# Dilated q/k projected as half-features, dilation 16 first, divisions per group, gate stores on SyncE

### What does this kernel compute?

```python
h = rmsnorm(x, g_mix)                                   # (B, 4096, 1024)
qa, ka, va, qb, kb, vb, fl, qm = split(h @ w_in)        # qa/ka: 3 groups x 4 heads x 64
# mixer A: for each group (window, dilation) in ((128,1), (512,4), (2048,16))
qa = partial_rope(rmsnorm_per_head(qa, g_qA), cos, sin) # rotary on features 0..15 of 64
ka = partial_rope(rmsnorm_per_head(ka, g_kA), cos, sin)
o_g, lse_g = banded attention of each residue class     # 128 keys back within the class
ya = sum_g softmax(lse)_g * o_g                         # = sum of numerators / sum of denominators
# mixer B: 8 heads of causal attention with forget gates  -> yb
# mixer M: 4 heads of cross attention on 256 memory tokens -> ym
gates = sigmoid(h @ w_gate + b_gate)                    # 3 x 1024
x = x + (g0*(ya @ w_a) + g1*(yb @ w_b) + g2*(ym @ w_m)) @ w_out
x = x + relu(rmsnorm(x) @ w_up)**2 @ w_down
```

### What does the change do?

- The columns of `w_in` for the dilated q/k are reordered on their way in, so that one chunk of 128 holds features 0 to 31 of four heads and the next one features 32 to 63 of the same heads. `proj_dil` takes both chunks for 512 tokens as one item: 48 items instead of 96. Both squared sums are added in one bank by a block matrix of 32, and one Ln, one Exp serve both. Only the first half is rotated; the second half is written to its staging tile by the norm's own VectorE operation, with the dilation's stride. Each finished group (q or k, four heads) is stored to `qksc` in eight pieces of 32 partitions, after its last item, from staging tiles that alternate from group to group.
- The dilations run in the order 16, 4, 1, in the projection and in the attention. The division of 512 tokens is queued as soon as its part of the last group (dilation 1) is complete. What is left is done before the forgetting attention begins.
- The gates are stored from SyncE's queue instead of GpSimd's, and from 8 buffers instead of 4.

```diff
-    for g in range(3):
+    for g in (2, 1, 0):
         groups.append((OFF_QA + g * 256, [2 * g, 2 * g + 1], GC_QA, DIL[g][1], bones, 1.0 / 64))
         groups.append((OFF_KA + g * 256, [6 + 2 * g, 7 + 2 * g], GC_KA, DIL[g][1], bones, 1.0 / 64))
...
+    def proj_dil(qbanks, ssb, rotbanks):
...
+        st2 = [[at(kb + 8 * s, T, n=NTG) for s in range(2)] for kb in (64, 181)]
+        items = [(n, tg) for n in range(6) for tg in range(NTG)]
...
+        def half(i, s, k0, k1):
...
+            bk = qbanks[(2 * i + s) % 4]
+            for kc in range(k0, k1):
+                MM(banks[bk][:, :], wq[n % 2][:, kc, s * 128:(s + 1) * 128], hT[:, kc, tg * 512:(tg + 1) * 512], kc == 0,
+                   kc == 7, [r_wq[n % 2]] + hT_reads(tg * 512, tg * 512 + 512), [rb[bk]])
...
+        def norm(i):
...
+            for s in range(2):
+                MM(banks[ssb][:, :], bones32, tm["sq%d" % s], s == 0, s == 1, [tm["r_sq%d" % s], r_cb], [rb[ssb]])
+            ACT(tm["rstd"], banks[ssb][:, :], AF.Ln, [rb[ssb], r_g], [tm["r_rstd"]], scale=1.0 / 64, bias=eps)
+            ACT(tm["rstd"], tm["rstd"], AF.Exp, [tm["r_rstd"]], [tm["r_rstd"]], scale=-0.5)
+            b0, b1 = qbanks[(2 * i) % 4], qbanks[(2 * i + 1) % 4]
+            STT(tm["qn"], banks[b0][:, :], gcols[:, gc:gc + 1], tm["rstd"], ALU.mult, ALU.mult,
+                [rb[b0], tm["r_rstd"], r_g], [tm["r_qn"]])
+            w = 512 // d
+            sg, r_sg = st2[n % 2][1]
+            dv = sg.rearrange("p (r n) -> p r n", r=d)[:, :, tg * w:(tg + 1) * w]
+            STT(dv, banks[b1][:, :].rearrange("p (n r) -> p r n", r=d), gcols[:, gc + 1:gc + 2],
+                tm["rstd"].rearrange("p (n r) -> p r n", r=d), ALU.mult, ALU.mult,
+                [rb[b1], tm["r_rstd"], r_g], [r_sg[tg]])
...
+            if tg == NTG - 1:
+                for s in (1, 0):
+                    sg, r_sg = st2[n % 2][s]
+                    for h in range(4):
+                        ch = groups[n][1][h // 2]
+                        o = (h % 2) * 64 + s * 32
+                        P.dma(qksc[ch, o:o + 32, :], sg[h * 32:h * 32 + 32, :], reads=list(r_sg),
+                              writes=[r_qkp[ch][(h % 2) * 2 + s]])
+
+        for i in range(ni + 2):
+            half(i, 0, 0, 4)
+            yield 4
+            rope(i - 2)
+            norm(i - 1)
+            yield 3
+            half(i, 0, 4, 8)
+            square(i, 0)
+            yield 4
+            half(i, 1, 0, 8)
+            square(i, 1)
+            yield 8
...
-            if k % 3 == 2 and q4 == 7:
-                finals.extend(mk_final(k // 3, c) for c in range(NTG))
+            if k % 3 == 2:
+                finals.append(mk_final(k // 3, q4))
...
-                    P.dma(gsc[tg, c, :, br, :], o, reads=[r_o], writes=[r_gsc[tg][c][br]], eng="pool")
+                    P.dma(gsc[tg, c, :, br, :], o, reads=[r_o], writes=[r_gsc[tg][c][br]])
...
-            if len(dil_finals) and u < 96:
+            if dil_finals:
                 dil_finals.pop(0)()
...
+    while dil_finals:
+        dil_finals.pop(0)()
...
     fx = fox_heads(0, 7)
-    run((take(fx, 24), 24), (fin(), 8))
-    run((rest(fx), 7 * 144 - 24), (gt, 768), (mem_attn(), 128), (wprep(), 16))
+    run((rest(fx), 7 * 144), (gt, 768), (mem_attn(), 128), (wprep(), 16))
...
+    w = shared["w_in"].copy()
+    qk = w[:, 0:1536].reshape(D, 6, 4, 2, 32).transpose(0, 1, 3, 2, 4)
+    w[:, 0:1536] = qk.reshape(D, 1536)
+    shared["w_in"] = w
```

More of the change, by code:

```diff
@@ L197, in _consts @@
     ones = np.ones((128, 128), np.float32)
+    b32 = np.kron(np.eye(4, dtype=np.float32), np.ones((32, 32), np.float32))
     rot = np.zeros((128, 128), np.float32)
-    for hb in (0, 64):
+    for hb in (0, 32, 64, 96):
         for e in range(8):
@@ L207, in _consts @@
     mask4 = np.concatenate([mcur, mprev, mcur, mprev], axis=1)
-    cb = np.concatenate([ident, bones, ones, rot, mask4], axis=1).astype(bf)
+    cb = np.concatenate([ident, bones, ones, rot, mask4, b32], axis=1).astype(bf)
     inv_freq = (500000.0 ** (-(np.arange(0, 16, 2, dtype=np.float32) / np.float32(16)))).astype(np.float32)
@@ L218, in _consts @@
     return cb, np.stack([ctab, stab])
-C_ID, C_BONES, C_ONES, C_ROT, C_MASK = 0, 128, 256, 384, 512
+C_ID, C_BONES, C_ONES, C_ROT, C_MASK, C_B32 = 0, 128, 256, 384, 512, 1024
 def run(*streams):
@@ L289, in build @@
     w_down_d = din("w_down", [4096, D])
-    cb_d = din("cb", [128, 1024], BF16)
-    gpk_d = din("gpk", [128, 64])
+    cb_d = din("cb", [128, 1152], BF16)
+    gpk_d = din("gpk", [128, 72])
     tabs_d = din("tabs", [2, 128, T])
@@ L307, in sbt @@
         return st.enter_context(nc.sbuf_tensor(name, list(shape), dt))
-    cb = sbt("cb_sb", [128, 1024], BF16)
+    cb = sbt("cb_sb", [128, 1152], BF16)
     r_cb = R("cb")
-    gcols = sbt("gcols", [128, 96])
+    gcols = sbt("gcols", [128, 104])
     r_g = R("gcols")
@@ L341, in build @@
     mask4 = cb[:, C_MASK:C_MASK + 512]
+    bones32 = cb[:, C_B32:C_B32 + 128]
     P.dma(cb[:], cb_d, writes=[r_cb])
     GC_GMIX, GC_GMLP, GC_GMEM = 0, 8, 16
-    GC_QA, GC_KA, GC_QB, GC_KB, GC_QM, GC_KM = 24, 25, 26, 27, 28, 29
-    GC_EPS = 30
+    GC_QA, GC_KA, GC_QB, GC_KB, GC_QM, GC_KM = 24, 26, 28, 29, 30, 31
+    GC_EPS = 72
     GC_BGATE = 32
@@ L350, in build @@
     GC_RAW = 57
-    GC_HBG = 64
+    GC_HBG = 76
     def load_params():
-        P.dma(gcols[:, 0:64], gpk_d, writes=[r_g], eng="act")
+        P.dma(gcols[:, 0:72], gpk_d, writes=[r_g], eng="act")
         def gscale(dst, src, s, n=1):
@@ L358, in load_params @@
         MEMSET("dve", gcols[:, GC_EPS:GC_EPS + 1], EPS, [r_g])
[L359 to L364, removed]
+        gscale(GC_QA, GC_RAW + 0, 0.125, 2)
+        gscale(GC_KA, GC_RAW + 2, 1.0, 2)
+        gscale(GC_QB, GC_RAW + 4, 0.125)
+        gscale(GC_KB, GC_RAW + 5, 1.0)
+        gscale(GC_QM, GC_RAW + 6, 128.0 ** -0.5)
+        gscale(GC_KM, GC_RAW + 7, 1.0)
         gscale(GC_HBG, GC_BGATE, 0.5, 24)
@@ L516, in build @@
     r_qk = [R() for _ in range(24)]
+    r_qkp = [[R() for _ in range(4)] for _ in range(12)]
     groups = []
-    for g in range(3):
+    for g in (2, 1, 0):
         groups.append((OFF_QA + g * 256, [2 * g, 2 * g + 1], GC_QA, DIL[g][1], bones, 1.0 / 64))
@@ L540, in build @@
     phase_a()
-    stg, r_stg = zip(*[at(181 + 8 * i, T, n=NTG) for i in range(2)])
     KmT, r_KmT = at(152, 4 * 256, n=4)
@@ L545, in build, with proj @@
     Vm = Vm.rearrange("p (b c) -> p b c", b=2)
-    def proj(n0, n1, qbanks, ssbanks, rotbanks, tmps):
+    def proj(n0, n1, qbanks, ssbanks, tmps):
         items = [(n, j, tg) for n in range(n0, n1) for j in range(2) for tg in range(NTG)]
         ni = len(items)
-        dil = groups[n0][3] > 0
         def mms(i, k0, k1):
@@ L579, in norm @@
             k = (n * 2 + j) % 2
[L580 to L584, removed]
+            STT(stg[k][:, tg * 512:(tg + 1) * 512], banks[bk][:, :], gcols[:, gc:gc + 1], tm["rstd"], ALU.mult, ALU.mult,
+                [rb[bk], tm["r_rstd"], r_g], [r_stg[k][tg]])
+            store(i)
         def store(i):
@@ L591, in store, with square @@
                 P.dma(qksc[ch], stg[k], reads=list(r_stg[k]), writes=[r_qk[ch]])
+        return mms, square, norm
+    def proj_dil(qbanks, ssb, rotbanks):
+        tmps = []
+        for i in range(2):
+            tm = {}
+            for nm, kb, dt in (("rstd", 80 + 7 * i, F32), ("qn", 82 + 7 * i, BF16), ("t1", 83 + 7 * i, F32),
+                               ("t2", 85 + 7 * i, F32), ("sq0", 172 + 2 * i, BF16), ("sq1", 173 + 2 * i, BF16)):
+                tm[nm], tm["r_" + nm] = at1(kb, 512, dt)
+            tmps.append(tm)
+        st2 = [[at(kb + 8 * s, T, n=NTG) for s in range(2)] for kb in (64, 181)]
+        items = [(n, tg) for n in range(6) for tg in range(NTG)]
+        ni = len(items)
+        def half(i, s, k0, k1):
+            if not 0 <= i < ni:
+                return
+            n, tg = items[i]
+            if s == 0 and k0 == 0 and tg == 0 and n > 0:
+                load_group(n + 1)
+            bk = qbanks[(2 * i + s) % 4]
+            for kc in range(k0, k1):
+                MM(banks[bk][:, :], wq[n % 2][:, kc, s * 128:(s + 1) * 128], hT[:, kc, tg * 512:(tg + 1) * 512], kc == 0,
+                   kc == 7, [r_wq[n % 2]] + hT_reads(tg * 512, tg * 512 + 512), [rb[bk]])
+        def square(i, s):
+            if 0 <= i < ni:
+                tm = tmps[i % 2]
+                bk = qbanks[(2 * i + s) % 4]
+                ACT(tm["sq%d" % s], banks[bk][:, :], AF.Square, [rb[bk]], [tm["r_sq%d" % s]])
+        def norm(i):
+            if not 0 <= i < ni:
+                return
+            n, tg = items[i]
+            tm = tmps[i % 2]
+            d, gc = groups[n][3], groups[n][2]
+            for s in range(2):
[11 more added lines that the diff above has]
+                [rb[b1], tm["r_rstd"], r_g], [r_sg[tg]])
@@ L595, in rope @@
                 return
-            n, j, tg = items[i]
-            tm = tmps[i % len(tmps)]
+            n, tg = items[i]
```

(57 more changed lines are left out.)

### What does the profiler show before the change?

The page is one execution under the profiler, slowest core; times in us unless marked ns, Lnnn a source line. Parts: engine busy times, 40 slices in busy tenths (PEclk is TensorE's granted clock), DMA queues, the critical chain, the costliest instruction groups (busy, mean ns, idle before and its releaser), DMA issues.

```text
span 3092.4 us, 46448 instructions; the slowest of 8 cores (3062.1 to 3092.4 us)
## 1 busy us (share of the span) xinstructions
PE 2771.1 (90%) x13328; PEld 1237.5 (40%) x13328; DVE 1417.9 (46%) x1801; ACT 1500.8 (49%) x2841; POOL 753.5 (24%) x922
## 2 busy tenths in 40 slices
PE   5788988998859999999898898989898989898988
PEld 2443333443324444444343333444444434444443
DVE  3455899677634554545545444141414141414131
ACT  2345766998857777778686772121212121212120
POOL 2112577433312222222222232020202020202000
PEclk9898999999879999999999999999999999999999
DMA  7733241654532453253232354454544454544343
GB/s 175 206 131 82 68 103 49 164 136 124 127 78 65 81 111 74 69 102 89 63 79 63 78 151 172 150 180 150 180 150 181 150 179 152 180 151 169 129 150 109
DMA packets 188230, 386.59 MB, mean 125 GB/s; under 512 B 80320, under 2 KB 124352, under 8 KB 165056
## 3 DMA queue, kind: packets, MB, share of 16 engines
q1 hardware_dynamic: 113200, 286.29, 28.4%
q0 software_dynamic: 74640, 97.30, 15.2%
q10 hardware_dynamic: 144, 0.03, 0.0%
HBM read 328.27 MB, written 110.89 MB: 142 GB/s over the span
## 4 chain that ended last, share of the span: by engine, by line
PE 78%; DVE 7%; issue 4%; DMA 4%; ACT 4%; POOL 2%; DVEq 0%; ACTq 0%; SPq 0%; POOLq 0%
PE bank L237 77%; DVE arena L246 5%; ACT arena L243 4%; POOL arena L246 1%; DMA arena<-w_in 1%; DVE arena L260 1%; PE bank L240 1%; DMA vsc<-arena 1%; DMA arena<-ysc 1%; DVE arena L256 1%; DMA ysc<-arena 0%; DMA arena<-qksc 0%; DVE arena L252 0%; DMA arena<-x 0%; DMA out<-arena 0%
## 5 line engine op out<-in xcount | busy, mean ns | idle before, releaser
L237 PE MATMUL bank<-arena 128*128 128x512 bf16 (+5 forms) x12444 | 2666.0, 372 | 223.5 <-DVE arena L246 74.5
L237 PEld LDWEIGHTS bank<-arena 128*128 128x128 bf16 (+1 forms) x12444 | 1174.8, 99 | 1639.7 <-issue 424.7
L243 ACT ACTIVATE arena<-bank 128x512 bf16<-128x512 f32 (+3 forms) x1926 | 1008.4, 568 | 859.5 <-PE bank L237 779.4
L246 DVE TENSOR_TENSOR arena<-bank,arena 128x512 f32<-128x512 f32 (+2 forms) x576 | 415.2, 730 | 522.8 <-PE bank L237 479.9
L243 ACT ACTIVATE arena<-arena 128x512 f32<-128x512 f32 (+4 forms) x384 | 240.2, 627 | 541.7 <-DVE arena L246 499.1
L246 POOL TENSOR_TENSOR arena<-arena 128x512 f32<-128x512 f32 (+1 forms) x224 | 333.2, 1487 | 669.4 <-DVE arena L246 554.0
L246 DVE TENSOR_TENSOR arena<-arena 128x512 bf16<-128x512 bf16 (+3 forms) x400 | 253.3, 633 | 390.8 <-ACT arena L243 375.4
L260 DVE RECIPROCAL arena<-bank 64x512 f32<-64x512 f32 (+1 forms) x96 | 322.0, 3355 | 74.3 <-PE bank L237 72.4
L243 ACT ACTIVATE arena<-bank,gcols 128x512 f32<-128x512 f32 (+2 forms) x396 | 271.8, 686 | 112.8 <-PE bank L237 86.4
L246 POOL TENSOR_TENSOR arena<-arena,cb_sb 128x128 bf16<-128x128 bf16 (+2 forms) x352 | 208.5, 612 | 280.4 <-ACT arena L243 277.3
L59 POOL DMA_DIRECT2D gsc<-arena x192 | 107.3, 559 | 630.7 <-DVE arena L252 466.3
(11 more groups left out here) (25 smaller groups left out, 172.9 us busy)
## 6 DMA issues: line engine op xcount, KB each, us to landing
arena<-wsc_up SPq DMA_DIRECT2D x64, 1024.0 KB, 5.7
arena<-wsc_dn SPq DMA_DIRECT2D x64, 1024.0 KB, 5.1
qksc<-arena SPq DMA_DIRECT2D x24, 1024.0 KB, 4.5
gsc<-arena POOLq DMA_DIRECT2D x192, 128.0 KB, 2.0
arena<-gsc SPq DMA_DIRECT2D x64, 384.0 KB, 4.2
arena<-x SPq DMA_DIRECT2D x64, 256.0 KB, 5.9
arena<-qksc SPq DMA_DIRECT2D x16, 1024.0 KB, 12.8
arena<-x SPq DMA_DIRECT2D x32, 512.0 KB, 7.4
```

What stands on the lines that cost most here:

```text
L237: P.op("pe", lambda e: e.matmul(out, lhsT=lhsT, rhs=rhs, start=start, stop=stop), reads, writes)
L243: P.op("act", lambda e: e.activation(out=out, in_=in_, func=func, **kw), reads, writes)
L246: P.op(eng, lambda e: e.tensor_tensor(out=out, in0=in0, in1=in1, op=op), reads, writes)
```

### How long did it take before?

| what | value |
|---|---|
| time, median of 3 runs | 3093.07 us (3091.58 to 3103.54) |
| the profiled execution's own time | 3094.55 us |
| span of its slowest core (core 3) | 3092.4 us |
| spans of the 8 cores | 3062.1 to 3092.4 us |
| granted TensorE clock, mean, core 3 | 0.958 |
| busy: PE, DVE, ACT, POOL | 2771.1, 1417.9, 1500.8, 753.5 us |

### What was expected?

The prediction took TensorE to bound the kernel nearly everywhere, with the change acting on three places where something else does. Projection 45, join -6, divisions 24 and gate stores 40 sum to 103 us, so 2990 us, range 2960 to 3030.

### What happened to the run time?

Run time went down by 3.8%.

The changed kernel is faster: the ratio of its time to that of the kernel before is 0.9615 (95% interval 0.9567 to 0.9664), which is 119 us of 3093.07 (3093.07 x 0.0385). The profiled execution is the one of 2978.08 us; its cores' spans are 2955.8 to 2976.5 us.

A forecast was written before the change was run, and what follows sets the result against it.

The forecast's parts named there:

- The dilated projection: Dilated projection, 272 to 541 us: VectorE bounds it at 260 us; after the change TensorE does at 224 us, gain 45 us.
- the join to the next stage: After the dilated projection: the next stage's first norm waits for the last group's eight stores, an estimated 6 us of loss.
- The divisions: Second head pair's divisions, spread over the last group: about 12 us idle there, some 40 of 76 us stay, net gain 24 us.
- The gate stores: Forgetting attention: TensorE waits 57.2 us for masks held behind gate stores on GpSimd; stores on SyncE remove 40 us.
- The rival by which the kernel would have been slower: Strided norms keep the projection at 269 us, gate stores on SyncE hold next q and k loads: 3125 us; slower 0.02.

### Why was the prediction right in the sum and wrong in one of its steps?

The kernel was forecast at 2990 us (2960 to 3030), faster with a chance of 0.95; it took 2976 and 2978 us, 119 us less than before by the ratio, where 103 were forecast. The main cause of the gain is the gate stores, moved from GpSimd's order to SyncE's: they alone took 67 us off (ratio 0.9784). The new projection alone took 43 us off (0.9861). Both together, with the old order of dilations and the old divisions, gave a ratio of 0.9580 (0.9542 to 0.9618), no worse than the whole change with 0.9615 (0.9567 to 0.9664). The third part of the change, the order and the divisions, gave nothing that could be measured; the two intervals leave it at most about 8 us (an estimate from them). By the start of the last gate store, mean of the cores, the two parts nearly add up: it comes 44.9 us earlier with the projection alone, 73.3 with the stores alone and 114.0 with both. That the forecast sum came so near is in part luck: the 24 us put down for the divisions did not come, and 27 more than forecast came from the gate stores.

**The dilated projection: right.** The prediction said that VectorE bound it (96 chunks at 2.71 us are 260 of 269 us) and that TensorE would bind after, at 224 us, with 6 us more at the join to the next stage: 39 us less in all. Measured: the stage with its join takes 222 us instead of 269, 47 us less, and VectorE's work in it falls from 235.47 to 144.29 us. Between 290 and 426 us TensorE works through 635 matmuls without a wait, 0.215 us each, which shows the bound; the forecast took 0.226. The new projection also took work off ScalarE (182.65 to 123.95 us) and GpSimd (175.07 to 94.53 us), so that it was VectorE which bound before rests on the rows of the kernel before, and no run took VectorE's work away by itself. The chain of waits of the changed kernel has the unbroken stretch and the join:

```profile
290.00 136.36 PE bank L238 x635
...
478.03 1.27 POOL arena L247
479.42 0.99 SPq L59
...
482.31 10.84 DMA qksc<-arena
493.24 0.76 DVE arena L257
```

The first norm of the next stage writes to the staging tile from which the last group's eight stores still read; VectorE waits 12.0 us and TensorE 8.5 us, where 6 were estimated.

One part of VectorE's relief was not foreseen: the multiply of two tiles in SBUF (the cosine table's) takes 681 ns instead of 1254. The outcome did not need it: at 1254 ns the 48 items would cost VectorE 48 x (1254 + 2 x 864 + 691) ns = 176 us, still under TensorE's 222. The timeline of the kernel before shows why the multiply was slow, VectorE and GpSimd side by side (start, length):

```profile
401.71 2.15 POOL L246 TENSOR_TENSOR arena<-arena 128x512 bf16<-128x512 f32 x1
...
403.67 0.75 DVE L246 TENSOR_TENSOR arena<-arena 128x512 f32<-128x512 bf16 x1
...
404.62 2.13 POOL L246 TENSOR_TENSOR arena<-arena 128x512 bf16<-128x512 f32 x1 [0.76 <-DVE arena L246]
...
406.24 1.06 DVE L246 TENSOR_TENSOR arena<-arena 128x512 f32<-128x512 bf16 x1
...
407.56 2.11 POOL L246 TENSOR_TENSOR arena<-arena 128x512 bf16<-128x512 f32 x1 [0.81 <-DVE arena L246]
...
408.80 1.42 DVE L246 TENSOR_TENSOR arena<-arena 128x512 f32<-128x512 bf16 x1
```

The later the GpSimd addition ends after the multiply began (0.19 us, then 0.51, then 0.87), the longer the multiply (0.75, 1.06, 1.42 us); in the changed kernel's timeline the multiply starts at 402.65 us, runs 0.68 us, and the addition starts at 403.55. The Trainium skill, page "SBUF — State Buffer", section "Who interferes with whom", says that a VectorE instruction with two inputs in SBUF contends with a GpSimd instruction that reads SBUF, while one with at most one such input doesn't, as long as it is outside the two-port performance modes. The trace agrees: the multiply whose other input is a PSUM bank takes 701 ns before and 691 after. No run here took the overlap away by itself.

**The divisions: wrong.** The prediction gave them 24 us: of the 76 us between the dilated attention and the gates some 40 stay, and 12 come on top in the attention's loop. Both sizes were near: 46 us are there, 37.2 of them a wait for the memory attention's first load of q, and TensorE is idle for 14.9 of the 54 us at the end of the last group. The failing step is that it took the whole difference as gain. TensorE had been idle for only 40.9 of the 76 us, and it still is for 38.7 of the 46. The 76 us held work as well, the first 24 blocks of the forgetting attention (48 matmuls) between the divisions. That work didn't vanish; it moved behind the first gate. With the old order and divisions the changed kernel's first gate store starts 9.0 us later, its stretch from the first to the last store is 8.8 us shorter, and the last store falls within 0.2 us of the same moment. On the kernel before this part alone even cost 8 us (ratio 1.0026, 1.0013 to 1.0038): the stretch of the gates grew by 18.5 us, of which TensorE's work is about 8 (801.21 us busy instead of 793.33) and its wait for GpSimd about 9 (67.7 us instead of 58.3). Why the moved work met more of that wait was not taken apart further; with the gate stores on SyncE the stretch grows by 8.8 us only.

**The gate stores: the mechanism right, the size too small, 40 us forecast and 67 measured.** The prediction said that a gate store in GpSimd's order holds the mask multiplies behind it until VectorE has written the gate, and that TensorE waits for these masks. With the stores alone moved to SyncE, TensorE's wait for GpSimd fell from 58.3 us to 6.0, which is 52 us. The rest is in TensorE's own time: for the same 3670 matmuls it is busy 775.93 us instead of 793.33, at a granted clock of 0.99 instead of 0.97. The timeline of GpSimd in the kernel before shows the mechanism:

```profile
1383.37 0.60 POOL L59 DMA_DIRECT2D gsc<-arena  x1 [2.89 <-DVE arena L252]
1383.98 1.20 POOL L246 TENSOR_TENSOR arena<-arena,cb_sb 128x128 bf16<-128x128 bf16 x3
1389.64 0.57 POOL L59 DMA_DIRECT2D gsc<-arena  x1 [4.47 <-DVE arena L252]
1394.22 0.54 POOL L59 DMA_DIRECT2D gsc<-arena  x1 [4.01 <-ACT arena L243]
1394.77 1.58 POOL L246 TENSOR_TENSOR arena<-arena,cb_sb 128x128 bf16<-128x128 bf16 x4
```

The same moments on TensorE:

```profile
1384.56 8.02 PE L237 MATMUL bank<-arena 128*128 128x384 bf16 x30 [2.68 <-POOL arena L246]
...
1395.36 14.84 PE L237 MATMUL bank<-arena 128*128 128x512 bf16 x71 [0.27 <-POOL arena L246]
```

The store at 1383.37 waited 2.89 us for its gate; the three masks behind it run as soon as it is out, waiting for nothing of their own, and TensorE had waited 2.68 us for them. The four masks at 1394.77 stood behind two stores that waited 4.47 and 4.01 us (the profile puts the end of the second wait down to ScalarE), but there TensorE had other work and lost only 0.27 us. Two rivals were tested. The stores on SyncE gave their 67 us with the four buffers of the kernel before, so the number of buffers isn't it. With the stores left on GpSimd but recorded three gates later, from eight buffers, the kernel took a ratio of 0.9790, 65 us less, though GpSimd was as busy as before (221.39 us); so its time for issuing isn't it either. What cost the time was a store that waited for its gate ahead of masks that were ready.

**The hole that stayed.** In the changed kernel TensorE waits 37.2 us for the memory attention's first q, the third piece in its order, while the DMA engines are 0.90 busy with gate weights, values and casts. With that attention begun later in the order and its load issued as early as now, the wait disappeared and the ratio was 0.9542 (0.9501 to 0.9583), yet the last gate store came only 15.3 us earlier. TensorE then waits 17.0 us for ScalarE from 790 to 920 us, where it waited 5.8, and 11.0 us for VectorE's reciprocals within the stage of the gates, where it waited 0.2, and the stretch between the gate stores grew by 3.4 us; the remainder was not settled.

The rival by which the kernel would have been slower (strided norms far slower, loads held behind gate stores on SyncE) did not happen: the norm's mean went from 750 to 864 ns, with the strided ones at about 1.1 us, and in the stage of the gates TensorE waited for no load of q and k.

### What carries over to other kernels?

An engine that computes and issues transfers does both in one order: a store that waits for its data holds every later operation of that engine, and the cure is to issue it where nothing follows in haste, or a few items later; here the two gave 67 and 65 us. Before counting a stretch with little work as gain, list the work in it and ask where it goes; here 9 us won ahead of the gates were lost again among them. When one bound is lifted from a loop, look at the join to the next stage, since stores that used to be spread now end in one burst.

### What did the runs show of the hardware that was not expected?

- The multiply of two SBUF tiles on VectorE (128x512) took 1254 ns on the mean while GpSimd added in every item, and 681 ns when GpSimd added in every second chunk only and at another moment.
- Waits cost more than their length: with 52 us of waits gone from the stage of the gates, TensorE's mean clock there rose from 0.97 to 0.99 and its busy time for the same matmuls fell by 17 us.
- A scalar_tensor_tensor (128x512) that reads its PSUM bank and its second input in strides of 4 or 16 elements, and writes runs of 128 or 32 elements one after the other, costs about 1.1 us, against 0.75 us for a plain one. In the changed kernel the mean of plain and strided ones together is 903 ns from 290 to 335 us (dilation 16) and 933 ns from 360 to 400 us (dilation 4), but 748 ns from 440 to 470 us (dilation 1, where none is strided). A strided one by itself, core 5:

```profile
339.52 1.14 DVE L257 SCALAR_TENSOR_TENSOR arena<-bank,gcols,arena 128x512 bf16<-128x512 f32 x1
```
